# The last stage of a hybrid decoder step, rebuilt: operand casts, banks, the norm and the last tile

## The edit

Only the last stage is rewritten (and a few small tiles that it needs). The embedding input is loaded by a DMA that casts to bfloat16, eight tiles deep and first issued two parts ahead, in place of a float32 load and a cast on GpSimd. The banks are fixed: tile t has the four banks that begin at 4(t mod 2), and its embedding transposes go into the third of them. The residual add moves from GpSimd to VectorE. The final norm is done tile by tile; mean square to inverse root goes by an add and a power of -0.5 on two [128, 1] operands on GpSimd, in place of a square root on ScalarE and a reciprocal on VectorE. The last tile is worked in two halves of 512 columns, and its second store is issued by ScalarE. The last three turns of the norm before the stage put their transposes into the second bank of the current tile's four.

```diff
+    def rsqrt(rs, ms, rd, Rrs):
+        em.op("pool", "tensor_tensor", dict(out=rs, in0=ms, in1=epsc, op=ALU.add), reads=rd + [Rexp], writes=[Rrs])
+        em.op("pool", "tensor_tensor", dict(out=rs, in0=rs, in1=nhalf, op=ALU.pow), reads=[Rrs, Rexp], writes=[Rrs])
...
-        b = nb()
+        b = nb() if bank is None else bank
...
+    def s7_p(t):
+        if t < NT:
+            em.dma("pool", pbf[t % NPB][:, :], ptile(t), Dpbf[t % NPB], writes=[Rpbf[t % NPB]])
...
+                for t_ in range(NPB):
+                    s7_p(t_)
...
-    def s7_cast(t):
-        if t < NT:
-            em.op("pool", "tensor_tensor", dict(out=pbf[t % 3][:, :], in0=pin[t % 4][:, :], in1=yst[0][:, 0:256], op=ALU.add),
-                  reads=[Rpin[t % 4], Rz7], writes=[Rpbf[t % 3]])
...
     def s7_a(t):
-        i = t % 2
-        s7_pin(t + 3)
-        s7_cast(t + 1)
-        b = nb()
+        s7b[t] = ((t % 2) * 4, (t % 2) * 4 + 2)
+        b = s7b[t][1]
...
+        s7_p(t + NPB)
...
-        em.op("dve" if t == NT - 1 else "pool", "tensor_tensor",
-              dict(out=x_res[:, t, :], in0=x_res[:, t, :], in1=tt7[i][:, :], op=ALU.add),
-              reads=[Rtt7[i]], writes=[Rx[t]])
+        em.op("dve", "tensor_tensor",
+              dict(out=x_res[:, t, cs], in0=x_res[:, t, cs], in1=tt7[i][:, cs], op=ALU.add),
+              reads=[Rtt7[i][h] for h in rr], writes=[Rx[t]] if t != LAST else [Rxl[h0]])
...
-            em.op("act", "activation", dict(out=ms, in_=ms, func=AF.Sqrt, bias=EPS, scale=1.0), reads=[Rms], writes=[Rms])
-            em.op("dve", "reciprocal", dict(out=rs, in_=ms), reads=[Rms], writes=[Rrs])
...
+    def s7_c1(t):
...
+        em.op("act", "activation", dict(out=junk[:, :], in_=x_res[:, t, :], func=AF.Square, scale=1.0 / 32.0, accum_out=ms),
+              reads=[Rx[t]], writes=[Rjunk, Rms])
+        rsqrt(rs, ms, [Rms], Rrs)
+        s7rs[t] = (rs, Rrs)
+
+    def s7_c2(t):
+        rs, Rrs = s7rs[t]
+        em.op("dve", "scalar_tensor_tensor", dict(out=x_res[:, t, :], in0=x_res[:, t, :], scalar=rs, in1=gfin[:, :],
+                                                  op0=ALU.mult, op1=ALU.mult),
+              reads=[Rrs, Rgfin], writes=[Rx[t]])
+        em.dma("sp", ytile(t), x_res[:, t, :], Dyo[t % 8], reads=[Rx[t]], final=True)
+
+    for k in range(NT):
         if k < 3:
-            s6_norm_steps(NT + k)
-        if k < NT:
-            s7_a(k)
-        if 0 <= k - 1 < NT:
+            s6_norm_steps(NT + k, (k % 2) * 4 + 1)
+        s7_a(k)
+        if 0 <= k - 1:
             s7_b(k - 1)
-        if k < NT:
+        if k < LAST:
             s7_mm(k)
-        if 0 <= k - 2 < NT:
-            s7_c(k - 2)
+        if 0 <= k - 2:
+            s7_c1(k - 2)
+            s7_c2(k - 2)
...
+    s7_mm(LAST, (0,))
+    s7_b(LAST, 0, 1)
+    s7_c1(LAST - 1)
+    s7_c2(LAST - 1)
+    s7_mm(LAST, (1,))
+    last_sq(0)
+    s7_b(LAST, 1, 2)
+    last_sq(1)
+    rsl = stat[:, c7 + 2 * NT + 2:c7 + 2 * NT + 3]
+    Rrs = Res()
+    em.op("pool", "tensor_tensor", dict(out=rsl, in0=msl[0], in1=msl[1], op=ALU.add),
+          reads=Rml, writes=[Rrs])
+    rsqrt(rsl, rsl, [Rrs], Rrs)
+    for h in range(2):
+        cs = slice(h * 512, (h + 1) * 512)
+        em.op("dve", "scalar_tensor_tensor", dict(out=x_res[:, LAST, cs], in0=x_res[:, LAST, cs], scalar=rsl, in1=gfin[:, cs],
+                                                  op0=ALU.mult, op1=ALU.mult),
+              reads=[Rrs, Rgfin, Rml[h]], writes=[Rxl[h]])
+        em.dma("sp" if h == 0 else "act", ytile(LAST)[:, cs], x_res[:, LAST, cs], Dyo[(LAST + 3 * h) % 8], reads=[Rxl[h]], final=True)
```

More of the change, by code:

```diff
@@ L239, in build_nc @@
     rcnt, o = sbt(o, [128, 4, 16], F32)
-    stat, o = sbt(o, [128, 4 * NT * 2], F32)
+    stat, o = sbt(o, [128, 160], F32)
     hdbuf, o = sbt(o, [128, 16], F32)
+    nhalf = hdbuf[:, 0:1]; epsc = hdbuf[:, 1:2]
     assert o <= SB_END, o
@@ L338, in build_nc @@
         tt7.append(t_)
[L339 to L342, removed]
+    junk, o = sbt(o, [128, D], BF16)
     assert o <= C0 + 34816
@@ L345, in build_nc @@
     gfin, o = sbt(o, [128, D], F32)
[L346 to L349, removed]
+    NPB = 8
     pbf = []
-    for i in range(3):
+    for i in range(NPB):
         t_, o = sbt(o, [128, 256], BF16)
@@ L354, in build_nc @@
     pT = []
-    for i in range(2):
+    for i in range(3):
         t_, o = sbt(o, [128, 2, 128], BF16)
@@ L480, in build_nc @@
               reads=[Rident], writes=[Rps[6]], sig=(i == NWARM - 1))
+    Rexp = Res()
+    em.op("pool", "memset", dict(ap=nhalf, constant=-0.5), writes=[Rexp])
+    em.op("pool", "memset", dict(ap=epsc, constant=EPS), writes=[Rexp])
     wins = [2, 4, 8, 16]
@@ L516, in norm_front, with norm_back @@
                   reads=[src_res, Rrs], writes=xn_res[1:2])
-    def norm_back(xn_t, xn_res, gidx, t):
+    def norm_back(xn_t, xn_res, gidx, t, bank=None):
         if not isinstance(xn_res, list):
             xn_res = [xn_res]
-        b = nb()
+        b = nb() if bank is None else bank
         for cch in range(8):
@@ L922, in build_nc @@
     sgc6 = [0]
+    Rpbf = [Res().inherit(Rwo) for _ in range(NPB)]; RpT = [Res().inherit(Rwo) for _ in range(3)]
+    Dpbf = [em.newsem("dpbf%d" % i) for i in range(NPB)]
+    def s7_p(t):
+        if t < NT:
+            em.dma("pool", pbf[t % NPB][:, :], ptile(t), Dpbf[t % NPB], writes=[Rpbf[t % NPB]])
     def s6_in(part, f0, nf, fl):
@@ L974, in build_nc, with s6_norm_steps @@
         else:
-            def s6_norm_steps(k):
+            def s6_norm_steps(k, bank=None):
                 if 0 <= k - 1 < NT:
@@ L978, in s6_norm_steps @@
                 if 0 <= k - 3 < NT:
-                    norm_back(xn6[(k - 3) % 3], Rxn6[(k - 3) % 3], 2, k - 3)
+                    norm_back(xn6[(k - 3) % 3], Rxn6[(k - 3) % 3], 2, k - 3, bank)
             for k in range(NT):
@@ L987, in build_nc @@
     mk7 = lambda n=2: [Res().inherit(*allact, *Rsg6, *Rxn6) for _ in range(n)]
[L988 to L991, removed]
-    s7b = {}
[L993 to L997, removed]
-        if t < NT:
-            em.dma("sp", pin[t % 4][:, :], ptile(t), Dpin[t % 4], writes=[Rpin[t % 4]])
@@ L1001, in s7_cast @@
-    def s7_cast(t):
-        if t < NT:
-            em.op("pool", "tensor_tensor", dict(out=pbf[t % 3][:, :], in0=pin[t % 4][:, :], in1=yst[0][:, 0:256], op=ALU.add),
-                  reads=[Rpin[t % 4], Rz7], writes=[Rpbf[t % 3]])
+    Rsg7 = [mk7(2), mk7(2)]; Rtt7 = [mk7(2), mk7(2)]
+    Rjunk = mk7(1)[0]
+    Dyo = [em.newsem("dyo%d" % i) for i in range(8)]
+    c7 = statc[0]
+    statc[0] += 2 * NT + 3
+    LAST = NT - 1
+    s7b = {}
+    dout = [0]
     def s7_a(t):
-        i = t % 2
-        s7_pin(t + 3)
-        s7_cast(t + 1)
-        b = nb()
+        s7b[t] = ((t % 2) * 4, (t % 2) * 4 + 2)
+        b = s7b[t][1]
@@ L1011, in s7_a @@
         for c in range(2):
             em.op("pe", "transpose", dict(out=psum_bf[:, b, c * 128:(c + 1) * 128],
[L1013 to L1026, removed]
@@ L1028, in s7_b, with s7_mm @@
-    def s7_b(t):
+                                          in_=pbf[t % NPB][:, c * 128:(c + 1) * 128], identity=ident[:, :]),
+                  reads=[Rpbf[t % NPB], Rident], writes=[Rps[b]], sig=(c == 1))
+        em.op("dve", "tensor_copy", dict(out=pT[t % 3][:, :, :], in_=psum_bf[:, b, 0:256].rearrange("p (c t) -> p c t", c=2)),
+              reads=[Rps[b]], writes=[RpT[t % 3]])
+        s7_p(t + NPB)
+    def s7_mm(t, halves=(0, 1)):
+        bg, bp = s7b[t]
+        for half in halves:
+            cs = slice(half * 512, (half + 1) * 512)
+            for k in range(8):
+                em.op("pe", "matmul", dict(out=psum[:, bg + half, :], lhsT=hnT[:, k, t * 128:(t + 1) * 128],
+                                           rhs=wpg_sb[:, k, cs], start=(k == 0), stop=(k == 7)),
+                      reads=[Rh[t], Rwpg], writes=[Rps[bg + half]], sig=(k == 7))
+        for half in halves:
+            cs = slice(half * 512, (half + 1) * 512)
+            for k in range(2):
+                em.op("pe", "matmul", dict(out=psum[:, bp + half, :], lhsT=pT[t % 3][:, k, :],
+                                           rhs=wple_sb[:, k, cs], start=(k == 0), stop=(k == 1)),
+                      reads=[RpT[t % 3], Rwple], writes=[Rps[bp + half]], sig=(k == 1))
@@ L1029, in s7_b @@
+    def s7_b(t, h0=0, h1=2):
         i = t % 2
         bg, bp = s7b[t]
[L1031 to L1035, removed]
@@ L1036, in s7_b @@
-        em.op("dve" if t == NT - 1 else "pool", "tensor_tensor",
-              dict(out=x_res[:, t, :], in0=x_res[:, t, :], in1=tt7[i][:, :], op=ALU.add),
-              reads=[Rtt7[i]], writes=[Rx[t]])
-    Rms7 = {}
-    def s7_c(t):
-        i = t % 2
[L1044 to L1055, removed]
-            em.op("act", "activation", dict(out=ms, in_=ms, func=AF.Sqrt, bias=EPS, scale=1.0), reads=[Rms], writes=[Rms])
-            em.op("dve", "reciprocal", dict(out=rs, in_=ms), reads=[Rms], writes=[Rrs])
```

(38 more changed lines are left out.)

## The computation

```python
def rmsnorm(x, g):
    y = x * lax.rsqrt(jnp.mean(x * x, axis=-1, keepdims=True) + EPS)
    return y * g
...
    x = x + (jax.nn.silu(gu[..., :D_FF]) * gu[..., D_FF:]) @ w_ffn_out
    x = x + jax.nn.sigmoid(rmsnorm(x, g_ple) @ w_ple_gate) * (p_l @ w_ple)
...
    y_prompt = rmsnorm(xp, g_final)     # D_MODEL 1024, D_PLE 256
    y_sample = rmsnorm(xs, g_final)
```

## Baseline

| | |
|---|---|
| time, median of 3 runs | 1036.83 us |
| profiled execution | 1038.97 us |
| its span, slowest core (core 3) | 1037.4 us |
| spans of the eight cores | 1027.9 to 1037.4 us |
| mean granted TensorE clock, core 3 | 0.971 |
| busy over the span: TensorE | 971.3 us (94%) |
| VectorE, ScalarE, GpSimd | 467.8, 278.9, 340.2 us |

### Profiler output for the unedited kernel

How to read it: one execution, slowest core, us unless ns; L and a number is a source line. 1 busy time by engine, 2 the same in 40 slices (tenths; PEclk the granted TensorE clock), 3 DMA queues, 4 the chain that set the end, 5 groups by cost and what they waited for, 6 DMA issues and landing times.

```text
span 1037.4 us, 15666 instructions; the slowest of 8 cores (1027.9 to 1037.4 us)
## 1 busy us (share of the span) xinstructions
PE 971.3 (94%) x5284; PEld 473.8 (46%) x5284; DVE 467.8 (45%) x597; ACT 278.9 (27%) x520; POOL 340.2 (33%) x294
## 2 busy tenths in 40 slices
PE   3689998899999999899999999999999999998994
PEld 3345444345444445444444444444444444454441
DVE  2663567422222238823626324522722541383656
ACT  2533332322222224321010110011011011363765
POOL 5347999333443320001010010012001600185662
PEclk8789999899999999999999999999999999998998
DMA  8854230943354465433244225042924400000333
GB/s 164 222 69 42 22 51 1 128 38 32 32 47 46 41 125 162 119 54 34 39 41 61 22 29 74 1 41 25 159 41 41 62 1 1 1 2 16 126 129 142
DMA packets 104222, 64.31 MB, mean 62 GB/s; under 512 B 89559, under 2 KB 91775, under 8 KB 104128
## 3 DMA queue, kind: packets, MB, share of 16 engines
q0 software_dynamic: 93280, 32.64, 29.0%
q1 hardware_dynamic: 10466, 30.09, 8.8%
q10 hardware_dynamic: 398, 0.58, 0.2%
HBM read 86.66 MB, written 9.50 MB: 93 GB/s over the span
## 4 chain that ended last, share of the span: by engine, by line
PE 77%; DVE 8%; issue 5%; DMA 4%; ACT 3%; POOL 2%; DVEq 0%; POOLq 0%; ACTq 0%; SPq 0%
PE psum L90 77%; DVE t L90 8%; DMA t<-xp 4%; ACT t L90 3%; POOL t L90 2%; DVEq L101 0%; POOLq L140 0%; ACT L90 0%; ACTq L101 0%; DVEq L140 0%; POOLq L101 0%; SPq L117 0%
## 5 line engine op out<-in xcount | busy, mean ns | idle before, releaser
L90 PE MATMUL psum<-t,t 128*128 128x512 bf16 (+2 forms) x5212 | 965.5, 348 | 53.6 <-DVE t L90 28.6
L90 PEld LDWEIGHTS psum<-t,t 128*128 128x128 bf16 (+1 forms) x5212 | 468.2, 99 | 550.5 <-issue 83.3
L90 DVE TENSOR_TENSOR t<-psum,t 128x1024 f32<-128x1024 f32 (+5 forms) x400 | 346.3, 870 | 461.5 <-PE psum L90 415.2
L90 ACT ACTIVATE t<-psum 128x128 f32<-128x128 f32 (+5 forms) x263 | 144.5, 552 | 558.0 <-PE psum L90 552.2
L90 POOL TENSOR_TENSOR t<-t,t 128x512 bf16<-128x512 f32 (+9 forms) x129 | 201.2, 1570 | 265.0 <-DVE t L90 245.3
L118 POOL DMA_DIRECT2D t<-w_ffn_in x44 | 38.8, 888 | 338.9 <-PE psum L90 338.6
L90 ACT ACTIVATE t<-t 128x1024 bf16<-128x1024 f32 (+3 forms) x136 | 86.0, 635 | 104.7 <-DVE t L90 50.6
L90 DVE SCALAR_TENSOR_TENSOR t<-t,t,t 128x512 f32<-128x512 f32 (+2 forms) x58 | 73.9, 1287 | 20.8 <-ACT t L90 17.3
L90 POOL TENSOR_TENSOR t<-t 128x2062 f32<-128x2062 f32 (+7 forms) x20 | 46.8, 2341 | 2.6
L90 ACT ACT_TABLE_LOAD x21 | 26.9, 1283 | 24.8 <-PE psum L90 18.1
L118 POOL DMA_DIRECT2D t<-w_in x32 | 28.8, 912 | 14.0 <-PE psum L90 12.9
(11 more groups left out here) (12 smaller groups left out, 18.0 us busy)
## 6 DMA issues: line engine op xcount, KB each, us to landing
t<-xp SPq DMA_DIRECT2D x32, 512.0 KB, 4.5
t<-w_ffn_in POOLq DMA_DIRECT2D x44, 256.0 KB, 5.5
t<-w_in POOLq DMA_DIRECT2D x32, 256.0 KB, 8.5
yp<-t SPq DMA_DIRECT2D x16, 512.0 KB, 2.7
t<-w_ffn_out POOLq DMA_DIRECT2D x4, 1024.0 KB, 12.1
t<-w_o POOLq DMA_DIRECT2D x1, 2048.0 KB, 22.7
t<-w_ple_gate POOLq DMA_DIRECT2D x1, 2048.0 KB, 24.7
t<-ppr SPq DMA_DIRECT2D x16, 128.0 KB, 2.7
```

What stands on the lines that cost most here:

```text
L90: fn = (lambda eng, meth=meth, kw=kw: getattr(eng, meth)(**kw))
```

## Forecast, written ahead of the run

The prediction took TensorE to pace the last stage, busy 9.40 of 10 us. Join 3.2, clock 1.5, steady part 3.5 and tail 3.5 sum to 11.7 us saved: 1025 us, range 1020 to 1031.

## Measured

Faster: a run takes 1.2% less time than it did.

The kernel with the change takes 1024.33 us, the median of four runs (1022.90 to 1026.39), against 1036.65 us (1036.42 to 1036.98) of the kernel before in four runs: a ratio of 0.9882, with a 95% interval of 0.9865 to 0.990. It is faster by 12.3 us, against the 11.7 us forecast. The profiled execution took 1024.13 us; its slowest core (core 7) has a span of 1022.5 us. Some executions, of the kernel before too, show a lower granted clock on the cores of one die and take up to 18% longer; all times here leave them out.

A forecast was written before the change was run, and what follows sets the result against it.

The forecast's parts named there:

- the join: Where the last stage meets the stage before: TensorE's 3.2 us wait for the embedding input should go; 1.1 us for norm stays.
- the slow clock: Right behind the join, granted clock averages 0.70 over 10 us: 3 us at most to spare, 1.5 us counted.
- The tail: Serial small work after the last matmul, 12.55 us: forecast at about 9 us, 3.5 us less.
- the steady part: Last stage between join and tail: six TensorE waits for ScalarE make 3.5 us; without table loads, with fixed banks, 3.5 us gained.
- the danger: VectorE in the last stage: the added adds bring it from 5.50 to at most 9.3 us of 10; slower 0.04.

## Review

### Why the prediction was right, and where its reasons were not

The main cause: TensorE, which sets the pace of the last stage, no longer stands still there. From the wait for the last norms to its last matmul it took 88.02 us before on the slowest core (86.95 to 88.17 over the eight) and takes 77.04 us after on every core; that is 11.0 of the 13.0 us that the stage lost. About half of it is the join (a pause of 3.17 us and the slow clock after it, some 2.6 us), and the other half (11.0 - 3.17 - 2.6 = 5.2 us) a loop between VectorE, GpSimd and ScalarE that ran at 9.79 us per two tiles against TensorE's 8.86. The tail after the last matmul went from 12.55 to 10.5 us.

- That the embedding input, cast by GpSimd behind the norm's scaling, made TensorE pause for 3.2 us at the join, and that loading it early would remove this: right. After, the only wait left is the 1.1 us for the norm. With the loads issued only when the stage begins, a pause came back (4.12 us), and the time went to 1031.44 us.
- That a part of the slow clock would go with the pause, counted at 1.5 us: right in kind, too small. Before, TensorE's weight loads came 0.43 us apart for about 5.3 us after the pause, at 1.2 GHz (granted clock 0.50 from 940.6 to 946.0 us), twice their spacing at 2.4 GHz, which loses about 2.6 us; after, the granted clock is 1.00 in the windows behind the join, so all of it went. With the late loads and their pause the clock fell again, to an average of 0.74 over 10 us, and cost 2.1 us.
- That the steady part would gain 3.5 us, since the table loads leave ScalarE and fixed banks free the buffers earlier: the step that failed, though its sign was right. It gained 5.2 us, and for another reason. I took the row "waits for ScalarE" (six of 0.6 us) at its word, in cause and in size: each pass of the loop cost 9.79 - 8.86 = 0.93 us, of which the row shows 0.6. The wait for a bank had ended about a microsecond before TensorE resumed; what it stood for was a small copy on VectorE, behind two scalings, which waited for reciprocal, root, table load, square and GpSimd's add in turn. With the table loads put back alone, TensorE's stretch stayed at 77.04 us; with the rotating banks put back alone it was 76.78 us. With the loads and the GpSimd add both back, and the banks fixed, a pair took 9.62 us again, and the kernel 1033.99 us. So moving the add (2.36 us on GpSimd, about 1.23 us on VectorE) is enough to bring the loop under TensorE's 8.86 us; the power is not needed for that. The load was a piece of that loop too (1.28 us of it); whether taking it out, with the add left on GpSimd and nothing new in GpSimd's queue, would have been enough as well is not shown.
- That the tail would shrink by 3.5 us: mis-sized, it was 2.0 us. The halved last tile, which I counted on, gives nothing: worked whole, the kernel took 1023.77 us with a tail of 10.4 us. In halves, the second half's product starts 2.7 us after the last matmul and not 0.4 us, since its sigmoid stands on ScalarE behind the first half's square, and that waits for VectorE's add; and two products of half a row take 1.37 us against 1.22 of a whole one. What does help there is the power in place of the root: with the root back the tail was 13.3 us, since two table loads of 1.28 us and two scalings stood ahead of the last half.
- That VectorE was the danger, with an add of up to 1.92 us: it did not come. That figure was of an add beside a GpSimd add; in the new steady part the add takes 1.23 us, and VectorE is busy 8.4 to 8.8 us of 10 without TensorE waiting for it. The real danger lay on the other side: with the power kept and the add left on GpSimd, the power queues behind the next tile's add, a tile takes 6.14 us, and the kernel takes 1049.80 us (one run), slower than before the change. The power needs the add to move; the add does not need the power.

That the sum of 11.7 us came close, to 13.0 us in the stage of the profiled executions and 12.3 us in the medians, is luck in part, because its errors went both ways: the clock (1.1 us) and the steady part (1.7 us) were set too low, the tail (1.5 us) too high.

Of the table loads, the Trainium skill (ScalarE: Activation LUTs, section "What ACT_TABLE_LOAD costs") gives 1283 ns for the load and about 1380 ns for a drain. The trace has 1.28 us for the load, and no drain: the square's last part ends 0.08 us before it and the root starts 0.01 us after it. The Trainium skill (ScalarE: Activation LUTs, section "Table sets: the hidden batching unit") advises batching calls by set. Here, once the add had moved, that advice decided nothing in the steady part, where the loads then lay off TensorE's path, and 2.8 us in the tail, where they lay on the path (13.3 against 10.5 us, with the pairing that goes with them).

What stays open: the kernel with add and root both back ran its loop at 9.62 us and not at 9.79. Its two scalings took 2.48 us and not 2.60; in the kernel before, those at 991.53 us began while GpSimd still ran its adds and casts (to 991.85 us), and those at 1020.89 us, with GpSimd done at 1020.52 us, took 2.48 us too. That would be most of it, but no run isolated it.

### What to carry to other kernels

When the pacing engine shows a short wait that repeats, follow the chain of what ended last over one period: if the pacing engine does not appear in it, the stage runs at the length of a loop through the other engines' queues, and work on what is not in the loop gives nothing: here one piece moved out of it gave the whole gain of the steady part, and the banks none. Ask of every small instruction that the pacing engine needs (here a copy of 0.28 us) what stands ahead of it in its engine's queue. Before moving half of a dependent pair between engines, see whether the other half then queues behind it: against the kernel before, the change was 12.3 us faster with both moves, 10.2 us faster with the add alone moved, 3.4 us faster with neither, and 12.4 us slower with the power alone (one run).

### What the runs showed of the hardware

A power of one column on GpSimd (two operations on [128, 1]) took about 0.9 us in one turn and 1.94 us in the next, by turns, through the whole steady part. In the long case it began at 986.85 us, an add on VectorE with both operands in SBUF ran from 987.15 to 988.38 us, and the power ended at 988.79 us; in a short case the power's second operation began 0.02 us ahead of VectorE's add and ran its 0.55 us beside it. The Trainium skill (SBUF — State Buffer, section "SBUF: two separate sides") describes a port pair that VectorE's operations with two SBUF inputs and GpSimd's operations that read SBUF share as an exclusive lock: the one that starts first has it for the whole instruction, and the other waits. The long case fits that, and so does the add of 1.92 us on VectorE that began behind a GpSimd add before the change. The short case does not show it: GpSimd began first, and VectorE's add took 1.25 us all the same. No run here isolated it. The long power cost nothing: the scaling waits 0.58 us for it in every second tile, and TensorE does not.

TensorE's granted clock stayed at 1.00 through pauses of 1.1 us, and through those of up to 1.5 us that came once a tile with the add on GpSimd. With add and root both put back, it fell to the lower level (0.50) behind a pause of 2.04 us on four cores of eight and not on the others; with the add on GpSimd, behind a pause of 2.97 us on seven of eight. At the pauses of 3.1 to 3.2 us of the kernel before and of 3.9 to 4.1 us of the one with late loads, it fell on all eight.
